# Turns one tile later at the change of layers, input weights split among the down products, tile-wise end, activations loaded first

### What does this kernel compute?

```python
for l in range(DEPTH):
    last = l == DEPTH - 1
    mod_lat = (silu_c @ w_ada[l] + b_ada[l]).reshape(b, 1, 6, d)
    mod_ctx = (silu_cc @ w_ada[l] + b_ada[l]).reshape(1, 1, 6, d)
    ...
    h = jnp.concatenate([modulate(rms_norm(ctx, norm1_g[l]), sh1_c, sc1_c),
                         modulate(rms_norm(x, norm1_g[l]), sh1_l, sc1_l)], axis=1)
    mix = token_mixer(h, n_ctx, last, w_in[l], ...)
    x = x + g1_l * mix[:, -n_lat:]
    if not last:
        ctx = ctx + g1_c * mix[:, :n_ctx]
    h2_lat = modulate(rms_norm(x, norm2_g[l]), sh2_l, sc2_l)
    ...
    if l % 2 == 0:
        f = swiglu(h2, dense_w1[l // 2], dense_w3[l // 2], dense_w2[l // 2])
    else:
        f = moe_swiglu(h2, moe_router[l // 2], moe_w1[l // 2], moe_w3[l // 2], moe_w2[l // 2])
    x = x + g2_l * f[:, -n_lat:]
    if not last:
        ctx = ctx + g2_c * f[:, :n_ctx]
return rms_norm(x, final_norm_g)
```

### Which lines change?

Seven edits. The activations are loaded on SP's queue ahead of all weights (before: on ACT's queue), and DVE waits for the rope table only where it uses it. At the change of layers each turn of a token tile comes one tile later: tile 0 behind the down products of tile 2, tile 1 behind those of tile 3, tiles 2 and 3 among the first input products; ACT and DVE modulate in the order that this gives. The first two input weight slabs of layer 1 are split among the last down products (`IN_AHEAD`: behind f = 19 and f = 21 of 22) and not behind them. The first two dense weights are split among the out products' tiles 2 and 3. At the end the gating and adding go tile by tile, and ACT runs one square root on a scratch value ahead of the last adds.

```diff
--- before.py
+++ after.py
@@ -174,6 +174,10 @@
              for k in range(counts[i])]
     at = [c for counts in ADA_FFN for c in counts]
     return steps[sum(at[:f]):sum(at[:f + 1])]
+
+
+
+IN_AHEAD = {FT - 3: 0, FT - 1: 1}
 
 
 def ada_due(f):
@@ -539,6 +543,8 @@
 
         @block.sync
         def _(sp):
+            sp.dma_start(x_res[:, 0:2, :], a["ctx"][0].rearrange("(t p) d -> p t d", p=P)).then_inc(sem("ctx_loaded"), 16)
+            sp.dma_start(x_res[:, 2:4, :], a["x"][0].rearrange("(t p) d -> p t d", p=P)).then_inc(sem("x_loaded"), 16)
             for i, (name, parts) in enumerate(slabs):
                 if i >= RING:
                     if i - RING in ada_v:
@@ -757,8 +763,8 @@
                         for kk in range(KD // parts):
                             k = part * KD // parts + kk
                             if s == 0 and kk == 0:
-                                if i == 2:
-                                    turn_tile(l, 1, range(NT), NT - 1)
+                                if i == 2 or l and i == 1:
+                                    turn_tile(l, 1, range(NT), i + 1)
                                 pe.wait_ge(sem("h_split1"), before_layer("h_split1", l) + t + 1)
                             mm = pe.matmul(out, hT_hi[:, k, tk(t)], w_hi[:, kk, :], start=(k == 0), stop=False)
                             if kk == 0:
@@ -1040,8 +1046,8 @@
                                     slab()
                                 pe.wait_ge(sem("dn_split"), 2 * f + 2)
                             down(f, t)
-                        if t:
-                            turn_tile(1, 1, range(NT), t - 1)
+                        if t >= 2:
+                            turn_tile(1, 1, range(NT), t - 2)
                     spent[0] += LAST_F // 2
 
 
@@ -1246,8 +1252,6 @@
         def _(act):
             act.dma_start(vec_rows[:, 0, :], a["vecs"][0:P, :]).then_inc(sem("vec_loaded_a"), 16)
             act.dma_start(vec_rows[0:V_ROWS - P, 1, :], a["vecs"][P:V_ROWS, :]).then_inc(sem("vec_loaded_b"), 16)
-            act.dma_start(x_res[:, 0:2, :], a["ctx"][0].rearrange("(t p) d -> p t d", p=P)).then_inc(sem("ctx_loaded"), 16)
-            act.dma_start(x_res[:, 2:4, :], a["x"][0].rearrange("(t p) d -> p t d", p=P)).then_inc(sem("x_loaded"), 16)
             act.dma_start(rope[:, :, :], a["rope"].rearrange("(t p) d -> p t d", p=P)).then_inc(sem("rope_loaded"), 16)
             act.dma_start(router[:, :, :], a["moe_router"][0].rearrange("(k p) n -> p k n", p=P))\
                .then_inc(sem("router_loaded"), 16)
@@ -1292,17 +1296,14 @@
             for l in range(DEPTH):
                 tq = tiles_q(l)
                 nq = len(tq) * P
-                def in_hi(s):
+                def in_hi(s, l=l):
                     i, w, w_hi, _ = in_weights(l, s)
                     act.wait_ge(loaded[i % RING], load_count[i])
                     if s >= 2:
                         act.wait_ge(*in_used(l, s - 2))
                     act.activation(w_hi, w, ACT.Copy).then_inc(sem("iw_hi_ready"), 1)
 
-                if l:
-                    in_hi(0)
-                    in_hi(1)
-                else:
+                if l == 0:
                     for i in range(NT):
                         squares(l, 1, range(NT), i)
                     in_hi(0)
@@ -1314,13 +1315,13 @@
                 else:
                     for i in range(NT - 1):
                         squares(l, 1, range(NT), i, added="dn_added")
-                        if i:
-                            modulate(l, 1, range(NT), i - 1, A1, 0)
+                    modulate(l, 1, range(NT), 0, A1, 0)
                     act.wait_ge(sem("dn_psum"), 2 * NT)
                     tile_hi(l, 0)
-                    modulate(l, 1, range(NT), 2, A1, 0)
+                    modulate(l, 1, range(NT), 1, A1, 0)
                     tile_hi(l, 1)
                     squares(l, 1, range(NT), 3, added="dn_added")
+                    modulate(l, 1, range(NT), 2, A1, 0)
                     tile_hi(l, 2)
                     modulate(l, 1, range(NT), 3, A1, 0)
                     tile_hi(l, 3)
@@ -1451,11 +1452,18 @@
                     act.wait_ge(sem("xn_ready2"), NT + t + 1)
                     act.activation(xn_part(0, t), xn[:, 2 + t, :], ACT.Copy).then_inc(sem("xn_hi_ready"), 1)
 
+                def weights_hi(n):
+                    i, w, w_hi, _ = ff_weights(n)
+                    act.wait_ge(loaded[i % RING], load_count[i])
+                    act.activation(w_hi, w, ACT.Copy).then_inc(sem("w_hi_ready"), 1)
+
                 for i in range(len(tq)):
                     if i:
                         modulate(l, 2, tq, i - 1, A2, 24)
                     if l and i:
                         rows_hi(0)
+                    if l == 0 and i >= 2:
+                        weights_hi(i - 2)
                     squares(l, 2, tq, i, added="x1_added")
                 if l == 0:
                     rows(l, 4, 4, "g2", lambda b: gate_rows[0][:, b // 2, (b % 2) * 512:(b % 2) * 512 + 512])
@@ -1464,18 +1472,10 @@
                     rows_hi(1)
                 modulate(l, 2, tq, len(tq) - 1, A2, 24)
                 if l == 0:
-
-                    def weights_hi(n):
-                        i, w, w_hi, _ = ff_weights(n)
-                        act.wait_ge(loaded[i % RING], load_count[i])
-                        act.activation(w_hi, w, ACT.Copy).then_inc(sem("w_hi_ready"), 1)
-
-                    weights_hi(0)
                     for by in "av":
                         act.wait_ge(sem(f"ht_taken_{by}2"), NT)
                     for k in range(KD):
                         act.activation(hT_hi[:, k, :], hT[:, k, :], ACT.Copy).then_inc(sem("h_hi_ready2"), 1)
-                    weights_hi(1)
                     weights_hi(2)
                     for f in range(FT):
                         act.wait_ge(sem("ff_psum"), 2 * f + 1)
@@ -1495,6 +1495,8 @@
                         act.activation(w_hi, w, ACT.Copy).then_inc(sem("dn_hi_ready"), 1)
                         act.wait_ge(sem("gT_ready"), f + 1)
                         act.activation(dn_g[:, f % LAST_F, 0, :], gT[:, f, :], ACT.Copy).then_inc(sem("dn_hi_ready"), 1)
+                        if f in IN_AHEAD:
+                            in_hi(IN_AHEAD[f], 1)
 
 
             act.wait_ge(sem("lgm_ready"), 1)
@@ -1611,6 +1613,7 @@
                     turned_back()
             experts(act, "act", expert)
 
+            act.activation(silu_junk[:, 0:1], ones[:, 0:1], ACT.Sqrt)
             rows(0, 2, 1, "fin", lambda b: fin_row[:, b * 512:b * 512 + 512])
             for t in range(2):
                 act.wait_ge(sem("xf_ready"), t + 1)
@@ -1732,13 +1735,12 @@
                .then_inc(sem("gq_ready"), 1)
             dve.wait_ge(sem("ctx_loaded"), 16)
             dve.wait_ge(sem("x_loaded"), 16)
-            dve.wait_ge(sem("rope_loaded"), 16)
 
             for l in range(DEPTH):
                 tq = tiles_q(l)
                 nq = len(tq) * P
                 qt = slice(tq[0], NT)
-                def in_lo(s):
+                def in_lo(s, l=l):
                     _, w, w_hi, w_lo = in_weights(l, s)
                     dve.wait_ge(sem("iw_hi_ready"), before_layer("iw_hi_ready", l) + s + 1)
                     dve.tensor_tensor(w_lo, w, w_hi, ALU.subtract).then_inc(sem("iw_split"), 1)
@@ -1748,9 +1750,6 @@
                         norm(l, 1, range(NT), i)
                     ada(0, 0, 3)
                     in_lo(0)
-                else:
-                    in_lo(0)
-                    in_lo(1)
                 def down_added(i):
                     for h in range(2):
                         dve.wait_ge(sem("dn_psum"), 2 * i + h + 1)
@@ -1819,6 +1818,7 @@
                 dve.tensor_scalar(ssg[:, :, :], ssg[:, :, :], 1.0 / HD, EPS, ALU.mult, ALU.add)\
                    .then_inc(sem("msg_ready"), 1)
 
+                dve.wait_ge(sem("rope_loaded"), 16)
                 dve.wait_ge(sem("rmsg_ready"), before_layer("rmsg_ready", l) + 1)
                 then(dve.reciprocal(ssg[:, :, :], ssg[:, :, :]))
                 for t in range(NT):
@@ -1940,29 +1940,28 @@
                     dve.tensor_tensor(xn_part(1, t), xn[:, 2 + t, :], xn_part(0, t), ALU.subtract)\
                        .then_inc(sem("xn_split"), 1)
 
+                def weights_lo(n):
+                    _, w, w_hi, w_lo = ff_weights(n)
+                    dve.wait_ge(sem("w_hi_ready"), n + 1)
+                    dve.tensor_tensor(w_lo, w, w_hi, ALU.subtract).then_inc(sem("w_split"), 1)
+
                 for i in range(len(tq)):
                     out_added(i, 0)
                     if i:
                         modulate(l, 2, tq, i - 1, A2, 24)
                     if l and i:
                         rows_lo(0)
+                    if l == 0 and i >= 2:
+                        weights_lo(i - 2)
                     out_added(i, 1)
                     norm(l, 2, tq, i)
```

(21 more changed lines are left out.)

### Where does the old version spend its time?

How to read it: one execution, slowest core, us unless ns; L and a number is a source line. 1 busy time by engine, 2 the same in 40 slices (tenths; PEclk the granted TensorE clock), 3 DMA queues, 4 the chain that set the end, 5 groups by cost and what they waited for, 6 DMA issues and landing times.

```text
span 2148.3 us, 24601 instructions
## 1 busy us (share of the span) xinstructions
PE 1898.6 (88%) x9587; PEld 1196.2 (56%) x9588; DVE 895.6 (42%) x1177; ACT 625.8 (29%) x1003; POOL 147.7 (7%) x123
## 2 busy tenths in 40 slices
PE   6999999998999999999997779988799877777776
PEld 3855478876877787854984246653278522222222
DVE  3256733447676634466554046540088300000001
ACT  3325422342222223444442035530077200000001
POOL 0006700000000000017000000000000000000000
PEclk8999999999999999999998999999999999999998
DMA  8642011326565522320346987768999699999996
GB/s 316 234 152 83 1 58 60 118 80 198 162 207 167 166 98 71 120 79 1 118 142 254 409 311 255 251 206 342 407 370 372 253 409 405 409 405 410 405 410 244
DMA packets 196720, 492.02 MB, mean 229 GB/s; under 512 B 9058, under 2 KB 85256, under 8 KB 190472
## 3 DMA queue, kind: packets, MB, share of 16 engines
q1 hardware_dynamic: 194576, 488.14, 61.9%
q10 hardware_dynamic: 2040, 2.41, 0.3%
HBM read 489.48 MB, written 1.05 MB: 228 GB/s over the span
## 4 chain that ended last, share of the span: by engine, by line
PE 60%; DMA 26%; DVE 7%; ACT 3%; issue 3%; POOL 1%; SPq 0%; ACTq 0%; DVEq 0%
DMA ring<-in_moe_w 23%; PE ps L1122 7%; PE ps L1141 5%; PE ps L1018 5%; PE ps L1171 4%; PE ps L996 2%; DVE arena L1670 2%; PE ps L999 2%; PE ps L1000 2%; PE ps L917 2%; PE ps L920 2%; PE ps L921 2%; PE ps L883 2%; PE ps L869 2%; PE ps L1182 2%
## 5 line engine op out<-in xcount | busy, mean ns | idle before, releaser
L1141 PE MATMUL ps<-ring,R_mem 128*64 128x512 f32 (+3 forms) x2048 | 352.1, 503 | 81.9 <-DMA ring<-in_moe_w 74.4
L1141 PEld LDWEIGHTS ps<-ring,R_mem 128*64 128x64 f32 (+1 forms) x2048 | 112.9, 131 | 305.6 <-DMA ring<-in_moe_w 158.3
L2094 DVE TENSOR_TENSOR R_mem<-R_mem,ps 128x512 f32<-128x512 f32 (+2 forms) x28 | 16.4, 587 | 530.9 <-PE ps L1141 530.9
L2076 DVE TENSOR_TENSOR e_parts<-ring,e_parts 128x2048 fp32r<-128x2048 f32 x84 | 192.1, 2292 | 88.2 <-ACT e_parts L1533 87.9
L1182 PE MATMUL ps<-ring 128*64 128x512 f32 (+1 forms) x896 | 178.9, 552 | 44.9 <-DMA ring<-in_moe_w 39.6
L1533 ACT ACTIVATE e_parts<-ring 128x2048 fp32r<-128x2048 f32 x84 | 160.6, 1916 | 117.7 <-PE ps L1141 53.1
L616 POOL TENSOR_SCALAR arena<-arena,rinv 128x512 f32<-128x512 f32 (+1 forms) x96 | 128.4, 1352 | 889.7 <-DVE rinv L1882 888.6
L1122 PE MATMUL ps<-e_parts,he_parts 128*128 128x512 f32 x672 | 167.2, 403 | 11.6 <-issue 7.0
L996 PE MATMUL ps<-hT_hi,ffw_hi 128*128 128x512 f32 x352 | 140.8, 400 | 18.2 <-DVE ring_lo L1959 13.7
L1122 PEld LDWEIGHTS ps<-e_parts,he_parts 128*128 128x128 f32 x672 | 126.4, 192 | 47.7 <-issue 14.8
L1182 PEld LDWEIGHTS ps<-ring 128*64 128x64 f32 (+1 forms) x896 | 47.7, 129 | 167.9 <-issue 87.1
(11 more groups left out here) (297 smaller groups left out, 2968.7 us busy)
## 6 DMA issues: line engine op xcount, KB each, us to landing
ring<-in_moe_w SPq DMA_DIRECT2D x336, 1024.0 KB, 13.2
ring<-in_w_ada SPq DMA_DIRECT2D x48, 1024.0 KB, 7.1
ring<-in_w_in SPq DMA_DIRECT2D x22, 1024.0 KB, 6.1
ring<-in_dense_w SPq DMA_DIRECT2D x44, 512.0 KB, 5.3
ring<-in_dense_w SPq DMA_DIRECT2D x11, 1024.0 KB, 5.0
ring<-in_w_out SPq DMA_DIRECT2D x8, 1024.0 KB, 6.2
ring<-in_w_o_mla SPq DMA_DIRECT2D x8, 512.0 KB, 6.5
ring<-in_w_o_gqa SPq DMA_DIRECT2D x8, 512.0 KB, 7.1
```

The costliest lines, as they stand in the source:

```text
L1141: mm = pe.matmul(ps[v.width * c:v.width * c + v.width, v.up_t[m] + half, at:at + wide], hTe[:, k, v.at:v.at + v.width], w[:, kk * cols + c ...
L2076: dve.tensor_tensor(e_parts[:, j % 3, 1, :], ring[x_slot(j)][:, 0:2048], e_parts[:, j % 3, 0, :], ALU.subtract).then_inc(sem("x_lo"), 1)
```

### How fast was the old version?

| | us |
|---|---|
| time before, median of 3 | 2149.33 (2148.68 to 2152.45) |
| the profiled execution's own time | 2150.07 |
| its span in the trace | 2148.3 |
| PE busy | 1898.6 (88%) |
| DVE busy | 895.6 (42%) |
| ACT busy | 625.8 (29%) |

### What was expected?

TensorE was taken to set the time at the change of layers, waiting 3.60 us for tile 0. Gains 5.0 + 3.0 + 1.4 + 0.8 = 10.2 us gave 2139.0 us, range 2135.5 to 2143.0.

### Did it help?

Run time stayed within half a per cent, down by 0.34%.

| us | before | after |
|---|---|---|
| time, median of 11 runs each | 2151.6 (2146.52 to 2155.12) | 2143.62 (2139.31 to 2148.73) |
| ratio, 95% interval | | 0.9966 (0.9956 to 0.9977) |
| profiled execution's own time | 2150.07 | 2142.06 |
| its span | 2148.3 | 2140.3 |

The change makes the kernel faster: 0.34% of 2150 us is 7.3 us, with an interval of 4.9 to 9.5 us.

What follows compares the result with a forecast made beforehand.

Steps and rivals of the forecast that it cites:

- later turns and moved splits together remove wait and slow clock, 5.0 us net: Change of layers: turns one down tile later and splits in idle time remove wait and slow stretch, 5.0 us net.
- 2 us given back: Change of layers: taken off the gain for each tile's serial DVE and ACT steps and tile 3's adds between splits.
- the one turn of 1.0 us: Change of layers: one turn (1.0 us) also leaves the stretch before the first input product.
- a slow clock of 1.72 + 0.93 us behind the wait also goes: Change of layers: slow down products (1.72 us) and slow transposes (0.93) vanish with the 3.60 us wait, 6.3 us together.
- activations first and the later rope wait win 3.0 us at the start: Start: adaLN sums copied at about 31.5 us instead of 35.01, weights landing as late as now; 3.0 us gain.
- may cost some: Start: the first input weights' landing may cost part of the gain, which was put at 3.0 us.
- The fear on its other side: Start: 2 MB of activations ahead of the first adaLN slab delay the sums by about 5 us; no separate chance given.
- 1.4 us at the dense FFN's start: Dense FFN's start: the first weights' split leaves the path, 1.07 us on ACT and part of DVE's, 1.4 us together.
- 0.8 us at the end: End: the 1.28 us table load leaves the path, against half a microsecond for finer steps; 0.8 us gain.
- nothing of this is swallowed later: Later stages: no gain should be lost, since the ring's slabs are only issued as TensorE releases them.
- the median of three runs is the level: Whole kernel: the gain of 10.2 us was taken from 2149.33 us, the kernel before's first measurement of three runs.

### Why the prediction missed, and what was right

The prediction was 2139.0 us with a range of 2135.5 to 2143.0, from a gain of 10.2 us on 2149.33. Measured were 2143.62 us and a ratio of 0.9966 (0.9956 to 0.9977), a gain of 7.3 us (4.9 to 9.5). Faster was right; the sum was too large and the range too narrow. Two things carried the time out of the range: the term for the start (3.0 us forecast, 1.92 measured) and the level that the gain was taken from.

**Main cause of the measured gain.** It is the move of the first two input weight splits of layer 1 from behind the down products into the idle time between them. That edit alone gave 0.9976 (0.9965 to 0.9987), 5.2 us. It let DVE add token tile 0 from 4.8 us after ACT's last down split, where it had been 7.8, and TensorE's wait for the first turn fell from 3.60 to 0.58 us. The stretch from that split to the end of token tile 3's split fell from 45.09 to 39.45 us in the profiled executions: 3.02 of the 5.64 us are the wait, and 2.6 go with the clock, which was 0.66 for ten microseconds behind the longer wait and 1.00 behind the shorter. The edits at the start, the dense FFN's start and the end together gave 0.9987 (0.9977 to 0.9997), 2.8 us. The product of these two ratios is 0.9963, beside the measured 0.9966.

**Step "later turns and moved splits together remove wait and slow clock, 5.0 us net".** The size fitted: the stretch fell from 45.09 to 39.97 us, by 5.12, and the two edits alone gave 5.2 us of time (0.9976, 0.9966 to 0.9985). The 5.0 does not quite follow from its own terms: 6.3 us less the 2 us given back are 4.3, and 5.3 with the one turn of 1.0 us. The reason was half wrong, since the two edits got one joint credit. With the tiles turned one tile later alone, and the splits left behind the down products, the stretch was 43.32 us and the time 0.9991 (0.9982 to 1.0), 1.9 us: the wait only moved, to 5.59 us ahead of the first input product. With the splits alone the stretch was 39.45 us, 0.5 less than with both. The "2 us given back" that the prediction took from the series of adds, norms and splits measured that 0.5 us. A modulation of 1.36 us leaves the shadow of the down products with the late turns, and the clock of the last 19 us was 0.91 with them and 1.00 without; the two are not told apart. The kernel with all edits except the later turns and the loading order ran at 0.9966 (0.9953 to 0.9978), the same as with them.

**Step "a slow clock of 1.72 + 0.93 us behind the wait also goes".** It was counted as certain, and it is not. In one execution with the same code at this place and the same wait (3.59 us) the granted clock stayed at 1.00 (2.4 GHz) and the stretch was 42.47 us; in the execution of the kernel before it was 0.66 over ten microseconds and the stretch 45.09. Of the 5.12 us read from two traces, 2.6 depend on whether the clock fell in that execution. The 1.68 us by which the later part of layer 1 was shorter (268.04 and 266.36) are of the same kind: the clock was 0.79 over 8 us of it in the two executions that had 0.66 behind the wait, and 1.00 in the six others. The timed gain is an average over both, and nothing here shows how often the clock falls.

**Step "activations first and the later rope wait win 3.0 us at the start".** It was sized too large: 1.92 us. The adaLN sums were no longer held up, as said, and DVE copied them at 32.31 and not 35.01, 2.7 us earlier. But ACT's split of the first input slab had to wait for the landing at 33.13 us and DVE's low part could only begin at 35.28, against 37.22 before: 1.94 us. In the kernel before, that slab landed at about the same time (issued at 19.39, 13.8 us to landing, so 33.2). The prediction named this landing as one that "may cost some", without a price of its own. The fear on its other side was sized too large as well: 2 MB of activations ahead of the weights moved the end of the adaLN products from 31.43 to 32.21 us, by 0.8 and not 5. The credit was shared wrongly: with only the rope wait moved and the activations still landing at 23 us, the first input product came at 41.52 us, with the activations first at 41.68. The rope table, 192 KB, took 26.0 us from issue to landing on ACT's queue behind the activations, and DVE's norms waited for it though they do not use it. The Trainium skill, DMA: Bandwidth & Descriptors, Queues, rings and completion order, says that each DMA engine takes turns between the queues that have work, a packet at a time. The landings fit such sharing: on ACT's queue beside the weights the second activation load took 21.7 us to land, on SP's queue ahead of them 8.1. No run here shows the packets themselves.

**Steps "1.4 us at the dense FFN's start" and "0.8 us at the end".** Both right in the trace of the whole change: 1.54 and 0.77 us. From the last turn of a token tile to the first FFN product the gain was 1.14 us there (5.58 to 4.44) and 1.41 in a second kernel with this edit (4.17). The Trainium skill, ScalarE: Activation LUTs, What ACT_TABLE_LOAD costs, gives about 1283 ns for a load; here it took 1.28 us before and after, and only its place changed.

**Step "nothing of this is swallowed later".** For the change of layers it held: with the two edits there and no others the stretch was 5.1 us shorter and the time 5.2 (3.2 to 7.3). For the three other places it stays open: with them alone the edited stretches were 4.2 us shorter and the time 2.8 (0.6 to 4.9), and the dense FFN's up products took 270.9 to 273.4 us with an early start and 270.9 to 271.7 with the old one.

**Step "the median of three runs is the level".** The kernel before was at 2149.33 in three runs, at 2151.6 in the 11 that stand beside the changed kernel, and at 2150.84 in a later 26 (2145.12 to 2154.14). With 2149.33 the measured ratio gives 2142.0 us, inside the range. Of the 4.6 us between 2139.0 and 2143.62, 2.3 are the level, and the other 2.3 are the gain, 8.0 us between the medians and not 10.2. The change of layers was forecast at 5.0 and timed at 5.2 us, so this rest lies with the start, the dense FFN's start and the end, forecast at 5.2 and timed at 2.8 together. The start accounts for 1.1 of it; the remainder is within the interval of that time and has no cause shown.

What stays open: whether the later turns cost the half microsecond that the stretch shows, as the ratios with and without them are equal to within their intervals of about a tenth of a per cent. The loading order was not run alone. It could have removed the same wait: in the kernel after, the rope table landed 9.6 us after its issue at 1.81, about when the first norm started (11.20).

### What carries over to other kernels?

When a chain of small steps on two helper engines is late for TensorE, look first at what stands ahead of the chain: here 4.2 us of DVE work with idle places of 3.6 us just before it, and moving that work gave all of the 5.2 us won at this place, while giving the consumer more time only moved the wait. Look over waits that a whole engine does early for data that it uses late; one such line held the start, and moving it alone brought the first input product from 43.60 to 41.52 us. And where an edit takes away a wait of a few microseconds, forecast the slow clock behind it as a chance, not as a sum. Before two traces are subtracted, compare their granted clock place by place: here 4.2 us between two executions were the clock's.

### What did the runs show of the hardware?

The clock behind a wait of TensorE is not decided by its length alone. The same 3.6 us wait ahead of the same transposes was followed by a granted clock of 0.66 over ten microseconds in two executions (the kernel before, and the one with only the rope wait moved) and of 1.00 in a third; that is 2.6 us of difference in one stretch of 45. With a shorter wait, the 2.59 us ahead of the first input product in the kernel with both edits at the change of layers, the last window still showed 0.91.

The two executions with 0.66 had a second low place, 0.79 over 8 us, 130 us behind the end of that stretch; the 130 us between ran at 1.00. The six others had 1.00 at that second place too, and their part of layer 1 ahead of the experts took 266.3 to 266.5 us, where the two took 268.0. The experts' code, the same everywhere, took 977.3 to 982.4 us.
